# Value matmuls alternated with FFN matmuls inside each attention step

### Which function is being tuned?

```python
def rms_norm(x, g):
    y = x * lax.rsqrt(jnp.mean(x * x, axis=-1, keepdims=True) + NORM_EPS)
    return y * g
...
        s1 = jnp.einsum('bhqd,bhkd->bhqk', q1_blk, k1).astype(jnp.float32) * scale + bias
        s2 = jnp.einsum('bhqd,bhkd->bhqk', q2_blk, k2).astype(jnp.float32) * scale + bias
        attn = jax.nn.softmax(s1, axis=-1) - lam * jax.nn.softmax(s2, axis=-1)
        return jnp.einsum('bhqk,bhkd->bhqd', attn.astype(v.dtype), v)
...
        y_attn = diff_attention(q, k, v, lam, rel_bias, subln_g[l], lambda_init)
        y_lru = bidirectional_rglru_group(xr, gr, ...)
        mixed = jnp.concatenate([y_attn, y_lru], axis=-1)
        h = h + jnp.einsum('bse,ed->bsd', mixed, w_out[l])
        n2 = rms_norm(h, ffn_norm_g[l])
        g = jnp.einsum('bsd,df->bsf', n2, w_gate[l])
        up = jnp.einsum('bsd,df->bsf', n2, w_up[l])
        h = h + jnp.einsum('bsf,fd->bsd', jax.nn.silu(g) * up, w_down[l])
    return rms_norm(h, final_norm_g)
```

### What does the change do?

The eight value matmuls of a step are no longer issued as one run after the step's FFN pieces. The pieces are split into single matmuls, and the step's loop over the eight value matmuls puts them in between in proportion: with five FFN matmuls (F) and eight value matmuls (V) the order is F V F V V F V F V V F V V. The waits of the run (exponentials or biased exponentials ahead of the first, a free bank ahead of the first, fourth and seventh in the first step of a unit) and its signal after the last are kept.

```diff
--- before.py
+++ after.py
@@ -850,19 +850,22 @@
             m = pe.matmul(out[:, w, :], lhsT=kc[rows, cols], rhs=k.qb[u % 2][rows, :], start=True, stop=True)
         m.then_inc(k.s_s, 1)
 
-    def values(g):
+    def value(g, r):
+
         u, kt = divmod(g, NT)
-        if is_near(g):
-            pe.wait_ge(k.s_mul, NEAR_BEFORE[g] + 1)
-        else:
-            pe.wait_ge(k.s_p, g + 1)
+        w, s = OUT[r]
+        if r == 0:
+            if is_near(g):
+                pe.wait_ge(k.s_mul, NEAR_BEFORE[g] + 1)
+            else:
+                pe.wait_ge(k.s_p, g + 1)
         vc = k.vr[g // KT_CHUNK % KVR]
-        for r, (w, s) in enumerate(OUT):
-            if kt == 0 and r % 3 == 0 and u:
-                pe.wait_ge(k.s_oo, 3 * (u - 1) + r // 3 + 1)
-            m = pe.matmul(out_region(k, r), lhsT=k.PT[g % NPT][:, w, s * P:(s + 1) * P], rhs=vc[:, kt % KT_CHUNK, 0:129],
-                          start=(kt == 0 and r % 3 == 0), stop=(kt == NT - 1 and r in (2, 5, 7)))
-        m.then_inc(k.s_pv, 1)
+        if kt == 0 and r % 3 == 0 and u:
+            pe.wait_ge(k.s_oo, 3 * (u - 1) + r // 3 + 1)
+        m = pe.matmul(out_region(k, r), lhsT=k.PT[g % NPT][:, w, s * P:(s + 1) * P], rhs=vc[:, kt % KT_CHUNK, 0:129],
+                      start=(kt == 0 and r % 3 == 0), stop=(kt == NT - 1 and r in (2, 5, 7)))
+        if r == 7:
+            m.then_inc(k.s_pv, 1)
 
     def begin(g):
 
@@ -922,10 +925,15 @@
     for step in range(PLAN.steps):
         if step < NSTEP:
             scores(step)
-        for g, m0, m1 in PLAN.pieces.get(step, ()):
-            piece(g, m0, m1)
-        if LAG <= step < NSTEP + LAG:
-            values(step - LAG)
+        units = [(g, m) for g, m0, m1 in PLAN.pieces.get(step, ()) for m in range(m0, m1)]
+        done = 0
+        for r in range(8):
+            while done * 8 < len(units) * (r + 1):
+                g, m = units[done]
+                piece(g, m, m + 1)
+                done += 1
+            if LAG <= step < NSTEP + LAG:
+                value(step - LAG, r)
 
 
 def act_main(k, act):
```

### What does the profiler show before the change?

How to read it: one execution, slowest core, us unless ns; L and a number is a source line. 1 busy time by engine, 2 the same in 40 slices (tenths; PEclk the granted TensorE clock), 3 DMA queues, 4 the chain that set the end, 5 groups by cost and what they waited for, 6 DMA issues and landing times.

```text
span 3122.9 us, 48924 instructions; the slowest of 8 cores (3110.3 to 3122.9 us)
## 1 busy us (share of the span) xinstructions
PE 2411.0 (77%) x17286; PEld 1263.5 (40%) x17286; DVE 1336.9 (43%) x1614; ACT 1638.0 (52%) x1878; POOL 116.0 (4%) x226
## 2 busy tenths in 40 slices
PE   0343324324894689999999999999999899999988
PEld 0220101102542354554555555555555445555534
DVE  1545565564110334345435444533643544343443
ACT  1429375664113685655665665565566556556400
POOL 0000000000000000001001000000100100000000
PEclk9985656656996899999999999999999999999989
DMA  8520325160236423424433453342443344244242
GB/s 119 161 46 7 42 39 62 19 74 7 72 100 196 140 74 105 123 87 140 119 111 99 134 145 99 111 132 94 125 125 98 112 130 132 90 122 125 62 133 77
DMA packets 291144, 311.41 MB, mean 100 GB/s; under 512 B 29000, under 2 KB 235976, under 8 KB 288240
## 3 DMA queue, kind: packets, MB, share of 16 engines
q1 hardware_dynamic: 289328, 283.12, 30.8%
q0 software_dynamic: 1584, 25.17, 6.9%
HBM read 299.75 MB, written 58.30 MB: 115 GB/s over the span
## 4 chain that ended last, share of the span: by engine, by line
PE 58%; ACT 3%; DVE 3%; issue 3%; SPq 2%; POOL 0%; DMA 0%; DVEq 0%; ACTq 0%; POOLq 0%
PE ps_x L911 21%; PE ps_o L863 13%; PE ps_x L917 10%; PE ps_s L850 10%; PE ps_x L902 4%; ACT sb_PT L946 2%; DVE sb_PT L1026 1%; SPq L772 1%; PE ps_x L906 0%; SPq L757 0%; ACT sb_P L941 0%; DVE sb_ga L989 0%; DVE sb_oo L1036 0%; PE ps_x L850 0%; ACT sb_tg L954 0%
## 5 line engine op out<-in xcount | busy, mean ns | idle before, releaser
L946 ACT ACTIVATE sb_PT<-ps_s,sb_farb 128x1024 bf16<-128x1024 f32 x788 | 879.6, 1116 | 621.5 <-PE ps_s L850 620.9
L911 PE MATMUL ps_x<-sb_n2T,sb_wr 128*128 128x512 bf16 x2816 | 706.0, 384 | 16.0 <-DVE sb_ga L989 11.1
L863 PE MATMUL ps_o<-sb_vr,sb_PT 128*128 128x129 bf16 x8192 | 649.6, 223 | 13.5 <-DVE sb_PT L1026 9.4
L863 PEld LDWEIGHTS ps_o<-sb_vr,sb_PT 128*128 128x128 bf16 x8192 | 545.8, 99 | 256.6 <-issue 64.2
L850 PE MATMUL ps_s<-sb_qb,sb_kr 64*128 64x512 bf16 x1920 | 381.8, 393 | 87.5 <-DMA sb_vr<-v_s 41.3
L911 PEld LDWEIGHTS ps_x<-sb_n2T,sb_wr 128*128 128x128 bf16 x2816 | 236.4, 98 | 350.6 <-issue 143.2
L917 PE MATMUL ps_x<-sb_wd,sb_actT 128*128 128x512 bf16 x1408 | 348.1, 381 | 0.0
L989 DVE SCALAR_TENSOR_TENSOR sb_ga<-sb_tg,ps_x 128x512 f32<-128x512 f32 x176 | 120.7, 686 | 514.7 <-ACT sb_tg L954 514.7
L1026 DVE TENSOR_TENSOR sb_PT<-sb_P,sb_strip 128x1024 bf16<-128x1024 f32 x184 | 224.5, 1225 | 248.9 <-ACT sb_P L941 184.5
L941 ACT ACTIVATE sb_P<-ps_s 128x1024 f32<-128x1024 f32 x172 | 176.6, 1027 | 157.1 <-PE ps_s L850 150.5
L379 PE MATMUL ps_pz<-sb_XCb,sb_wbd 128*128 128x512 bf16 x64 | 37.2, 581 | 259.9 <-ACT sb_Rb L417 182.8
(11 more groups left out here) (106 smaller groups left out, 2079.4 us busy)
## 6 DMA issues: line engine op xcount, KB each, us to landing
sb_wr<-w_gate_b SPq DMA_DIRECT2D x88, 512.0 KB, 4.7
sb_wr<-w_up_b SPq DMA_DIRECT2D x88, 512.0 KB, 6.3
sb_vr<-v_s SPq DMA_DIRECT2D x128, 260.0 KB, 3.5
sb_kr<-k_s SPq DMA_DIRECT2D x128, 256.0 KB, 3.0
sb_strip<-gvx_scr SPq DMA_DIRECT2D x32, 576.5 KB, 5.1
sb_xt<-x SPq DMA_DIRECT2D x32, 512.0 KB, 3.5
sb_hblk<-x SPq DMA_DIRECT2D x32, 512.0 KB, 4.8
sb_wr<-w_out_b SPq DMA_DIRECT2D x32, 512.0 KB, 5.2
```

The costliest lines, as they stand in the source:

```text
L863: m = pe.matmul(out_region(k, r), lhsT=k.PT[g % NPT][:, w, s * P:(s + 1) * P], rhs=vc[:, kt % KT_CHUNK, 0:129], start=(kt == 0 and r % 3 = ...
L911: m = pe.matmul(bank(k, g), lhsT=slot[:].rearrange("p (j n) -> p j n", j=DC)[:, j, cols], rhs=k.n2T[:, j, :], start=(j == 0), stop=(j == D ...
L946: act.activation(out=k.PT[g % NPT][:], in_=src, func=AF.Exp, bias=k.farb[:, h, side:side + 1]).then_inc(k.s_p, 1)
```

### How long did it take before?

| | |
|---|---|
| time, median of 3 runs | 3117.51 us (3117.06 to 3118.67) |
| profiled execution, its own time | 3123.9 us |
| span of its slowest core | 3122.9 us (all cores 3110.3 to 3122.9) |
| TensorE matmul busy | 2411.0 us, 77% of the span |
| ScalarE busy | 1638.0 us, 52% |
| VectorE busy | 1336.9 us, 43% |
| value matmuls (L863) | 8192, 649.6 us busy |
| gate and up matmuls (L911) | 2816, 706.0 us busy |
| chain that ended last | PE 58%, ACT 3%, DVE 3% |
| TensorE busy, 1500 to 1750 us | 242.43 of 250 us, granted clock 0.99 |

### What happened to the run time?

The kernel needs nearly the same time, 0.42% more.

| | before | after |
|---|---|---|
| time, median of 6 runs | 3118.49 us (3117.06 to 3122.16) | 3301.01 us (3131.03 to 3455.93) |
| ratio of undisturbed runs | 1 | 1.0042, 95% interval 1.0023 to 1.0061 |
| profiled execution, its own time | 3123.9 us | 3131.03 us |
| span of its slowest core | 3122.9 us | 3130.0 us |
| PE, ACT, DVE share of the span | 77%, 52%, 43% | 77%, 52%, 43% |

In four of the six runs after, and in some runs of the experiments, the cores of one die ran at a lower granted clock (0.78 to 0.86 against 0.90), which makes the median here; every ratio compares the runs without that. The ratio means 13 us (7 to 19) on 3118 us: slower.

A forecast was written before the change was run, and what follows sets the result against it. TensorE was taken to set the pace in the 896 attention steps after the first 128. The sum was 3117.5 + 8 + 1.5 - 3 = 3124 us, 8 in 10 between 3108 and 3150.

The forecast's parts named there:

- No gain from alternating, and no cost: Alternated steps after the first 128: each value matmul keeps exactly one, already hidden, weight load behind it; counted as zero.
- a gain of 29 us from 0.004 us less for each value matmul: Value runs: a long matmul ahead hides 0.004 us, 8 x 896 times; near 3096 us; faster by over 0.2%: 0.16.
- a loss of 36 us from 0.01 us at each change: Value-to-FFN changes, four a step: fixed cost 0.01 us each, 3160 us; no chance of its own given.
- The wait at the turn: Unit turns: TensorE waits for the first ps_o copy, about 0.3 us at about 27 turns, plus 8 us.
- the second and third bank are free in time: Unit turns: the later two ps_o banks are emptied before their value matmuls need them; no added time.
- Part of the loss taken back by the waits of the scores: Scores matmuls: their existing waits for exponentials absorb some of the loss, minus 3 us.
- Waits for biased exponentials: TensorE's waits for biased exponentials grow by perhaps 1 to 2 us, entered as plus 1.5 us.

### Why was the prediction right in direction and half as large as the loss?

The forecast was 3124 us, 6.5 us above before; the kernel got 13 us slower (ratio 1.0042, 1.0023 to 1.0061).

**The main cause is the wait for the accumulator banks at unit turns.** When a unit ends, VectorE empties three PSUM banks in three copies, and the first value matmul of the next unit must wait for the first. Issued in one run behind five FFN matmuls it came 1.4 us after the scores started, when the first bank had long been free. Alternated, it comes behind only one FFN matmul and stands on TensorE's queue, with the other FFN matmuls, which need nothing from those banks, stuck behind it. An ordinary turn step takes 2.36 us instead of 1.96, and the turn steps together grew by 10.6 of the 13 us. With the 32 turn steps alone put back to the old order, and alternation kept in all others, the kernel took 3120.7 us against 3120.4 (ratio 1.0003); with only the turn steps alternated it took 3132.4 us (ratio 1.0036); with all eight value matmuls ahead of all FFN matmuls at the turns, an ordinary turn took 3.03 us and the ratio was 1.0084.

**No gain from alternating, and no cost: right.** The prediction counted zero for the changes between value and FFN matmuls, since each value matmul still has one weight load behind it. Both orders give steps of 1.96 us, and an FFN matmul starts 0.057 us after a value matmul (median), just as a value matmul does. Neither rival showed up: not a gain of 29 us from 0.004 us less for each value matmul, and not a loss of 36 us from 0.01 us at each change. The Trainium skill, page "TensorE: Matmul & The Clock Gate", section "Wait — 56ns, not 53.3ns?", puts a fixed 2.5 ns or so on each matmul at the full clock beside its columns. That is 216 ns for 512 columns and 56 for 129 by that page, an estimate; both traces agree, with 216 and 57 ns from start to start (medians).

**The wait at the turn: right mechanism, too small.** The prediction took 0.3 us at each of 27 turns, 8 us. It set the bank's release at 0.6 us after the start of the copy; the value matmul in fact starts 0.71 us after it, a copy of about 0.55 us and 0.16 us more until the matmul starts. That makes 0.40 us, and on core 0 it was paid at 24 turns, with 0.26 us at one more and nothing at three: 9.9 us. This term was mis-sized by 1.9 us. That the second and third bank are free in time held at the ordinary turns. The idle time in the rows grew by only 7.7 us on core 0 (3.8 to 11.5), since an idle time there begins at the modelled end of the matmul ahead and leaves 0.16 us of each ordinary turn out.

**Part of the loss taken back by the waits of the scores: wrong.** The prediction subtracted 3 us, because the scores waited on exponentials for some time anyway. That wait was 40.0 us before and 40.0 us after on the same core. A loss was taken back only where TensorE waited for something else right behind the turn, and on core 0 that was so at one turn: its step grew from 3.13 to 3.55 us, and the next, whose FFN matmuls wait for their normed input, shrank from 5.05 to 4.63 us. So 0.4 us came back, and not 3. **Waits for biased exponentials, plus 1.5 us: also wrong**; they were 9.3 us before and 9.4 us after.

**A turn at which VectorE was late already** had no term in the prediction, and it cost most. VectorE has a bias product and a sum of squares in its queue ahead of the copies there, in both kernels. Before (first rows) and after (second), core 0:

```profile
2684.29 1.23 DVE L1026 TENSOR_TENSOR sb_PT<-sb_P,sb_strip 128x1024 bf16<-128x1024 f32 x1
...
2684.50 0.39 PE L850 MATMUL ps_s<-sb_qb,sb_kr 64*128 64x512 bf16 x2
...
2684.82 1.25 PE L917 MATMUL ps_x<-sb_wd,sb_actT 128*128 128x512 bf16 x5
...
2685.43 1.22 DVE L1000 SCALAR_TENSOR_TENSOR sb_junkm<-sb_hblk 128x1024 bf16<-128x1024 f32 x1
...
2686.57 1.35 DVE L1036 COPY sb_oo<-ps_o 128x387 f32<-128x387 f32 x3
2687.27 1.07 PE L863 MATMUL ps_o<-sb_vr,sb_PT 128*128 128x129 bf16 x8 [1.20 <-DVE sb_oo L1036]
...
2688.28 0.39 PE L850 MATMUL ps_s<-sb_qb,sb_kr 64*128 64x512 bf16 x2
```

```profile
2700.28 0.39 PE L850 MATMUL ps_s<-sb_qb,sb_kr 64*128 64x512 bf16 x2
...
2700.61 0.39 PE L920 MATMUL ps_x<-sb_wd,sb_actT 128*128 128x512 bf16 x1
...
2701.21 1.22 DVE L1008 SCALAR_TENSOR_TENSOR sb_junkm<-sb_hblk 128x1024 bf16<-128x1024 f32 x1
...
2702.36 1.35 DVE L1044 COPY sb_oo<-ps_o 128x387 f32<-128x387 f32 x3
...
2703.05 0.24 PE L865 MATMUL ps_o<-sb_vr,sb_PT 128*128 128x129 bf16 x1 [2.06 <-DVE sb_oo L1044]
2703.11 0.61 PE L920 MATMUL ps_x<-sb_wd,sb_actT 128*128 128x512 bf16 x1
...
2705.69 0.61 PE L850 MATMUL ps_s<-sb_qb,sb_kr 64*128 64x512 bf16 x2
```

The step grows from 3.78 to 5.41 us and the one behind it from 1.96 to 2.31, 1.98 us together; on the other seven cores the pair takes as long. The order alone makes 0.40 us of it, as at the other turns: on core 0 of the run that alternated only the turns, TensorE waited just as long (2.06 us), but its clock did not fall, and the step took 4.18 us with 1.96 behind it. The other 1.6 us go with the fallen clock (last section).

**What the sum would have been:** 9.9 us for the waits, less 0.4 taken back, plus 1.6 for the clock is 11.1 us, near the 11.0 us that the turn steps and the steps behind them grew by (mean of the eight cores). The other 2.1 us lie in the remaining steps. With the turns put back and alternation in all other steps, these steps had 1.5 us; with only the turns alternated, 1.4 us. What makes them is open, and it is within the interval of the ratio.

### What carries over to other kernels?

On an engine that works its queue in order, moving an instruction earlier moves its wait in front of everything behind it: the independent work that used to stand ahead of a waiting instruction was its cover. Before mixing two streams in a queue, look at the few steps where one of them waits for another engine (here 25 of about 900), size the wait from the start of the producing instruction to the start of the waiting one in a trace, and leave the cover where it is in those steps. Alternating long and short matmuls gained nothing here.

### What did the runs show of the hardware that was not expected?

**Behind a wait of 2 us TensorE's clock fell, though not every time.** Windows of the kernel after around the late turn above (length, busy time and instructions of each engine, granted clock, DMA share, GB/s):

```profile
2698.00:2702.00 4.00, 3.00 (x23) 1.33 (x19) 3.76 (x4) 2.05 (x2) 0.00 (x0) 1.00 0.18 59
2702.00:2703.00 1.00, 0.00 (x0) 0.00 (x0) 1.00 (x4) 0.00 (x0) 0.26 (x2) 1.00 0.34 107
2703.00:2704.00 1.00, 0.95 (x5) 0.58 (x6) 1.00 (x3) 0.00 (x0) 0.49 (x1) 0.56 0.78 189
2704.00:2706.00 2.00, 2.00 (x10) 0.89 (x8) 2.00 (x2) 0.00 (x0) 0.00 (x0) 0.50 0.11 41
2706.00:2707.00 1.00, 1.00 (x8) 0.43 (x7) 0.04 (x1) 0.55 (x1) 0.00 (x0) 0.73 0.08 33
2707.00:2709.00 2.00, 2.00 (x19) 1.08 (x17) 1.23 (x1) 0.93 (x2) 0.00 (x0) 1.00 0.97 322
```

After TensorE stood idle for 2.06 us the granted clock went from 1.00 to 0.50, the level of 1.2 GHz, and stayed low for about 3 us, through work that kept TensorE busy; an FFN matmul lasted 0.61 to 0.63 us there against 0.38. At the same turn of the kernel before, with a wait of 1.20 us, it stayed at 1.00:

```profile
2686.00:2688.00 2.00, 0.67 (x7) 0.37 (x6) 2.00 (x6) 0.07 (x1) 0.74 (x2) 1.00 0.42 109
2688.00:2690.00 2.00, 2.00 (x17) 1.03 (x16) 2.00 (x2) 1.02 (x1) 0.00 (x0) 1.00 0.40 115
```

The length of the wait did not settle it alone. At this turn the clock fell on all eight cores of the kernel after and on seven of the run with only the turns alternated, each with 2.06 us idle. It stayed at 1.00 on core 0 of that run, whose two rows follow (the wait ended at 2694.11), and on three of the four cores 0 to 3 of the run with the values first, with 2.38 us idle. With the 1.20 us of before, and of the run with the turns put back, it fell on none of 16 cores.

```profile
2692.00:2694.00 2.00, 0.04 (x1) 0.00 (x0) 2.00 (x5) 0.91 (x1) 0.21 (x2) 1.00 0.64 208
2694.00:2696.00 2.00, 1.89 (x15) 1.11 (x16) 2.00 (x4) 0.00 (x0) 0.54 (x1) 1.00 0.18 64
```

The Trainium skill, page "TensorE: Matmul & The Clock Gate", section "What's actually happening", says that the share of clock pulses passed to the array follows how busy it has recently been; these rows agree with that, since the clock fell only where TensorE had just stood idle longer.

**A change between two kinds of matmul on every other instruction was free**, with other weights, another moving tile and another PSUM bank each time: 1.96 us a step in both orders.
